# Eight input projections of the second block as three fp32r products of high and low parts

**Profile.** One profiled execution on the slowest core, in us unless ns is written; L12 is line 12 of the kernel. 1 busy time (PEld: TensorE's weight loads), 2 busy tenths in 40 slices (PEclk: granted clock), 3 DMA queues, 4 the chain that ended last, 5 costly groups with the idle time before them and its releaser, 6 DMA issues.

```text
span 2178.3 us, 48286 instructions
## 1 busy us (share of the span) xinstructions
PE 2003.2 (92%) x20926; PEld 1719.2 (79%) x20926; DVE 1246.6 (57%) x2133; ACT 918.2 (42%) x1085; POOL 30.8 (1%) x61
## 2 busy tenths in 40 slices
PE   8999999999999999999999999999999787777776
PEld 7998859889999989988589989999877663443333
DVE  5887868488687557896695796775433210000001
ACT  5554545574556354546464654564422210000001
POOL 0000000000000000000000000000000000000000
PEclk9999999999999999999999999999999898888887
DMA  6564334544455544554434544545775899999996
GB/s 229 181 214 168 136 139 153 179 151 174 166 183 187 203 160 170 211 191 143 149 130 154 184 164 163 186 179 192 268 312 197 334 420 421 422 422 422 422 421 261
DMA packets 71647, 498.90 MB, mean 229 GB/s; under 512 B 8400, under 2 KB 8528, under 8 KB 13120
## 3 DMA queue, kind: packets, MB, share of 16 engines
q1 hardware_dynamic: 66528, 480.75, 57.6%
q0 software_dynamic: 4384, 14.75, 2.0%
q10 hardware_dynamic: 576, 1.05, 0.2%
HBM read 495.37 MB, written 1.15 MB: 228 GB/s over the span
## 4 chain that ended last, share of the span: by engine, by line
PE 68%; DMA 13%; DVE 8%; ACT 5%; SPq 3%; issue 2%; DVEq 0%; ACTq 0%
PE bank L995 27%; PE bank L1000 14%; DMA arena<-stream 12%; SPq L830 3%; PE bank L1237 3%; PE bank L1005 3%; PE bank L983 2%; PE bank L940 2%; PE bank L928 2%; PE bank L1503 2%; DMA ring<-stream 1%; PE bank L1031 1%; PE bank L988 1%; PE bank L1340 1%; PE bank L1213 1%
## 5 line engine op out<-in xcount | busy, mean ns | idle before, releaser
L2475 DVE TENSOR_TENSOR ring_r<-ring,weights_and_u_split 128x2048 fp32r<-128x2048 f32 x88 | 201.5, 2292 | 94.1 <-ACT weights_and_u_split L1876 90.5
L1000 PE MATMUL bank<-weights_and_u_split,ring_r 128*128 128x256 f32 x1880 | 246.3, 283 | 0.0
L1000 PEld LDWEIGHTS bank<-weights_and_u_split,ring_r 128*128 128x128 f32 x1880 | 234.8, 192 | 0.0
L1503 PE MATMUL bank<-arena 128*32 128x256 f32 x1744 | 146.3, 470 | 93.2 <-DMA arena<-stream 92.2
L2810 DVE COPY arena<-bank 128x128 f32<-128x128 f32 x32 | 9.3, 292 | 382.7 <-PE bank L1521 382.7
L995 PE MATMUL bank<-weights_and_u_split,hidden_and_weights_high 128*128 128x256 f32 x1664 | 211.6, 284 | 0.0
L995 PEld LDWEIGHTS bank<-weights_and_u_split,hidden_and_weights_high 128*128 128x128 f32 x1664 | 203.6, 192 | 5.0 <-issue 4.3
L1876 ACT ACTIVATE weights_and_u_split<-ring 128x2048 fp32r<-128x2048 f32 x88 | 167.7, 1908 | 76.6 <-PE bank L1000 38.3
L1503 PEld LDWEIGHTS bank<-arena 128*32 128x32 f32 x1744 | 57.5, 126 | 173.7 <-DMA arena<-stream 139.0
L2475 DVE TENSOR_TENSOR ring_r<-ring,hidden_and_weights_high 128x2048 fp32r<-128x2048 f32 x64 | 146.2, 2287 | 34.6 <-ACT hidden_and_weights_high L1876 34.6
L2076 DVE SCALAR_TENSOR_TENSOR arena<-bank,par,arena 128x255 f32<-128x255 f32 (+1 forms) x272 | 111.3, 475 | 49.8 <-ACT arena L1679 49.8
(11 more groups left out here) (431 smaller groups left out, 3563.7 us busy)
## 6 DMA issues: line engine op xcount, KB each, us to landing
ring<-stream SPq DMA_DIRECT2D x323, 1024.0 KB, 4.9
arena<-stream SPq DMA_DIRECT2D x115, 1024.0 KB, 26.4
u<-stream SPq DMA_DIRECT2D x14, 1024.0 KB, 26.2
arena<-rows_scratch POOLq DMA_DIRECT2D x48, 256.0 KB, 4.2
place_of_rows<-stream SPq DMA_DIRECT2D x2, 1024.0 KB, 6.6
place_of_parameters<-stream SPq DMA_DIRECT2D x2, 1024.0 KB, 7.0
h<-x_d ACTq DMA_DIRECT2D x4, 256.0 KB, 5.5
out<-arena SPq DMA_DIRECT2D x2, 512.0 KB, 2.6
```

The costliest lines, as they stand in the source:

```text
L1000: mm = pe.matmul(bank[:, c * S:(c + 1) * S], wlo[k][:, c * P:(c + 1) * P], yhi[k] if xhi is None else xhi[:, k, :], start=False, stop=(end ...
L1503: mm = pe.matmul(G[0][g:g + 32, 0:S], xe[:, 2 * j + k, a * SLOTS:(a + 1) * SLOTS], w[:, k, g * 8:g * 8 + S], start=(j == k == 0), stop=(j ...
L2475: tt(scan_high_or_low(k, ring_r[:, POS[k] % RING, :]), scan_high_or_low(k, w), high(k).bitcast(F32), ALU.subtract)\
```

**Starting point.**

| | before |
|---|---|
| median of three runs | 2178.26 us |
| profiled execution, its time / its span | 2180.22 / 2178.3 us |
| TensorE busy (of the span) | 2003.2 us (92%) |
| VectorE busy | 1246.6 us (57%) |
| ScalarE busy | 918.2 us (42%) |
| GpSimd busy | 30.8 us (1%) |
| eight input units, the line of their product: first and last start of a product | 1581.3 and 1652.3 us |
| TensorE busy in that line, from 1580 to 1656 us | 57.2 us |
| read from memory | 495.37 MB, 228 GB/s over the span |

**Reference program.**

```python
# second block, for one sequence of 256 tokens and 1024 channels, all in float32
mod = silu(c) @ w_ada + b_ada                  # six vectors of 1024
u = rms_norm(x, norm1_g) * (1 + scale1) + shift1
t = u @ w_in                                   # 1024 x 2048: q, k, v (512 each) and the pooled part (512)
q, k, v, up = split(t, 4)
attn = diff_attention(rope(q), rope(k), v)     # four heads, two softmaxes each
pooled = multiscale_pool(up) @ w_pool * pool_scale
x = x + gate1 * (concat(attn, pooled) @ w_out)
u = rms_norm(x, norm2_g) * (1 + scale2) + shift2
x = x + gate2 * hierarchical_moe(u)            # router, 32 experts, two of them for each token
out = rms_norm(x, final_g)
```

**Modification.** Each of the eight units becomes 48 fp32r products. The high part of the weights goes to one of two buffers in turn: GpSimd copies it for the first unit, ScalarE for the other seven. VectorE writes the low part over the unit in the ring. The modulated input is no longer kept as such: ScalarE writes its high part, VectorE its low part over the unmodulated input. The buffers take space in which expert units 4 to 6 lay (two of them move, one place more is used at that time); these three are loaded only when the last of the eight input units is done, right behind a ring unit (the last of the modulation), and ahead of the four units of the output projection.

```diff
-E_EARLY = 7
+E_EARLY = 4
...
+        WIN_HIGH, U2HI = (96, 72), 80
...
-        ONCE_AT = {2: 64, 3: 72, 4: 80, 5: 88, 6: 96, 7: 32}
+        ONCE_AT = {2: 64, 3: 88, 4: 72, 5: 80, 6: 96, 7: 32}
...
+        def win_parts(k):
+            slot = WIN_AT[k] % RING
+            return ring[:, slot, :], flat_r(WIN_HIGH[k % 2], KC), ring_r[:, slot, :]
...
                 elif second and 5 <= early < E_EARLY + 3:
                     sp.wait_ge(h_new.sem, h_new.at(DEPTH, 0))
                     expert_unit(early - 3)
+                elif second and early == WIN_AT[-1] + RING:
+                    sp.wait_ge(*done2(WIN_AT[-1]))
+                    for e in (4, 5, 6):
+                        expert_unit(e)
...
+                w, high, _ = win_parts(0)
+                pool.wait_ge(whi_ok.sem, whi_ok.at(DEPTH, 0))
+                pool.wait_ge(*landed2(WIN_AT[0]))
+                nc.gpsimd.tensor_copy(high, w).then_inc(whi_ok.sem, 1)
...
-            def gemm2(m, x):
+            def gemm2(m):
                 b, before = use2(m)
-                pe.wait_ge(*landed2(m))
+                nth = WIN_AT.index(m)
+                pe.wait_ge(whi_ok.sem, whi_ok.at(DEPTH, nth + 1))
                 pe.wait_ge(freed[b].sem, before)
-                w = ring[:, m % RING, :].rearrange("p (k m) -> p k m", k=KC)
+                _, whi, wlo = win_parts(nth)
+                whi, wlo = (x.rearrange("p (k m) -> p k m", k=KC) for x in (whi, wlo))
+                uhi = chunks_r(U2HI, KC)
+                if nth == 0:
+                    for part, w in enumerate((whi, wlo)):
+                        if part:
+                            pe.wait_ge(wlo_ok.sem, wlo_ok.at(DEPTH, 1))
+                        for k in range(KC):
+                            if not part:
+                                pe.wait_ge(uhi_ok.sem, uhi_ok.at(DEPTH, k + 1))
+                            for c in range(2):
+                                pe.matmul(G[b][:, c * S:(c + 1) * S], w[:, k, c * P:(c + 1) * P], uhi[:, k, :],
+                                          start=(c == part == k == 0), stop=False, skip_group_check=True)
+                    for k in range(KC):
+                        pe.wait_ge(ulo_ok.sem, ulo_ok.at(DEPTH, k + 1))
+                        for c in range(2):
+                            mm = pe.matmul(G[b][:, c * S:(c + 1) * S], whi[:, k, c * P:(c + 1) * P], u_r[:, k, :],
+                                           start=False, stop=(k == KC - 1), skip_group_check=True)
+                    mm.then_inc(unit_done.sem, 1)
+                    return
+                for c in range(2):
+                    for part, x in enumerate((uhi, u_r)):
+                        for k in range(KC):
+                            pe.matmul(G[b][:, c * S:(c + 1) * S], whi[:, k, c * P:(c + 1) * P], x[:, k, :],
+                                      start=(c == part == k == 0), stop=False, skip_group_check=True)
+                pe.wait_ge(wlo_ok.sem, wlo_ok.at(DEPTH, nth + 1))
                 for c in range(2):
                     for k in range(KC):
-                        if m == WIN_AT[0] and c == 0:
-                            pe.wait_ge(u_ready.sem, u_ready.at(DEPTH, KC + k + 1))
-                        mm = pe.matmul(G[b][:, c * S:(c + 1) * S], w[:, k, c * P:(c + 1) * P], x[:, k, :],
-                                       start=(k == 0), stop=(k == KC - 1))
+                        mm = pe.matmul(G[b][:, c * S:(c + 1) * S], wlo[:, k, c * P:(c + 1) * P], uhi[:, k, :],
+                                       start=False, stop=(k == KC - 1), skip_group_check=True)
                 mm.then_inc(unit_done.sem, 1)
...
+            def win_split(k):
+                act.wait_ge(*landed2(WIN_AT[k]))
+                act.wait_ge(*(done2(WIN_AT[k - 2]) if k >= 2 else (unit_done.sem, B2)))
+                w, high, _ = win_parts(k)
+                act.activation(high, w, ACT.Copy).then_inc(whi_ok.sem, 1)
...
             def modulate2(n):
-                for c in range(KC if n == 2 else 6):
-                    act.wait_ge(ur_ready.sem, ur_ready.at(n - 2, c // 2 + 1))
-                    scale, shift = ((48, 0), (56, 24))[n - 2]
-                    act.activation(u[:, c, :], u[:, c, :], ACT.Identity, scale=mod[:, scale + c:scale + c + 1],
-                                   bias=mod[:, shift + c:shift + c + 1]).then_inc(u_ready.sem, 1)
+                if n == 2:
+                    act.wait_ge(unit_done.sem, B2)
+                    for c in range(KC):
+                        act.wait_ge(ur_ready.sem, ur_ready.at(0, c + 1))
+                        act.activation(chunks_r(U2HI + c, 1)[:, 0, :], u[:, c, :], ACT.Identity,
+                                       bias=mod[:, c:c + 1]).then_inc(uhi_ok.sem, 1)
+                    return
+                for c in range(6):
+                    act.wait_ge(ur_ready.sem, ur_ready.at(1, KC - 4 + c // 2 + 1))
+                    act.activation(u[:, c, :], u[:, c, :], ACT.Identity, scale=mod[:, 56 + c:57 + c],
+                                   bias=mod[:, 24 + c:25 + c]).then_inc(u_ready.sem, 1)
...
             modulate2(2)
             if upto == "ada":
                 return
+            win_split(1)
             win_read(0)
+            win_split(2)
             win_read(2)
+            win_split(3)
             ada_read2(1)
             win_read(4)
+            win_split(4)
             win_read(6)
             ada_read2(2)
             exps(0)
+            win_split(5)
             win_read(7)
             ada_read2(3)
             exps(1)
+            win_split(6)
             win_read(1)
+            win_split(7)
             win_read(3)
             win_read(5)
...
+            def win_low(k):
+                dve.wait_ge(whi_ok.sem, whi_ok.at(DEPTH, k + 1))
+                w, high, low = win_parts(k)
+                tt(low, w, high.bitcast(F32), ALU.subtract).then_inc(wlo_ok.sem, 1)
...
+                if n == 2:
+                    for c in range(KC):
+                        stt(u[:, c, :], h[:, c, :], mod[:, scale + c:scale + c + 1], rstd[:, 1, 0, :], ALU.mult, ALU.mult)\
+                            .then_inc(ur_ready.sem, 1)
+                    for c in range(KC):
+                        dve.wait_ge(uhi_ok.sem, uhi_ok.at(DEPTH, c + 1))
+                        stt(u_r[:, c, :], u[:, c, :], mod[:, shift + c:shift + c + 1], chunks_r(U2HI + c, 1)[:, 0, :].bitcast(F32),
+                            ALU.add, ALU.subtract).then_inc(ulo_ok.sem, 1)
                     return
...
             norm2(1, "fin1_g", None)
+            win_low(0)
...
+            win_low(1)
+            win_low(2)
             rope(0, 0)
+            win_low(3)
             rope(2, 1)
             ada_keep2(1)
+            win_low(4)
             values_kept(0)
             maxima(0)
             weights(0)
             ada_keep2(2)
+            win_low(5)
             maxima(1)
             pool_means()
+            win_low(6)
             ada_keep2(3)
             turned(0)
             rope(1, 2)
+            win_low(7)
             weights(1)
             turned(1)
```

More of the change, by code:

```diff
@@ L266, in program @@
         as_r, at = {}, 0
-        for name, first, n in (("hidden_low", 0, 42), ("scan_weights_high", 42, 16), ("weights_and_u_split", 58, 40), ("hidden_and_weights_high", 102, 28)):
+        for name, first, n in (("hidden_low", 0, 42), ("scan_weights_high", 42, 16), ("weights_and_u_split", 58, 46), ("hidden_and_weights_high", 104, 26)):
             if first > at:
@@ L323, in program @@
         HID, FT, PLE, PLG = 8, (98, 100), 42, 50
-        WHI, UHI, HIDHI = (58, 66, 74), 82, 102
+        WHI, UHI, HIDHI = (58, 66, 74), 82, 104
         WHI1, ULO1 = (106, 114, 122), 90
@@ L1258, in win @@
             def win(j):
-                gemm2(win_unit(j), u)
+                gemm2(win_unit(j))
             def rope_turn(j):
@@ L1415, in _ @@
                     if i == 0:
-                        pe.wait_ge(u_ready.sem, u_ready.at(DEPTH, 2 * KC + k + 1))
+                        pe.wait_ge(u_ready.sem, u_ready.at(DEPTH, KC + k + 1))
                     for g in QUARTERS:
@@ L2674, in _ @@
             norm2(3, 56, 24)
-            dve.wait_ge(ur_ready.sem, ur_ready.at(1, 4))
-            dve.wait_ge(u_ready.sem, u_ready.at(DEPTH, 2 * KC + 6))
+            dve.wait_ge(ur_ready.sem, ur_ready.at(1, KC - 4 + 4))
+            dve.wait_ge(u_ready.sem, u_ready.at(DEPTH, KC + 6))
             for c in (6, 7):
```

**After the run.** New time over old: 1.0038, so close to no change.

The changed kernel took 2183.41 us, the median of eight runs (2181.15 to 2188.11), against 2177.89 us for the kernel before (eight runs, 2171.52 to 2179.71): a ratio of 1.0038, 95% interval 1.0023 to 1.0052, so slower. Runs of one kernel lie up to 7 or 8 us apart. The profiled execution took 2181.59 us with a span of 2179.7 us, 1.4 us above the span before (2178.3 us), and hides the loss: it came to the end of the first block, where nothing was changed, 6.8 us earlier.

The account below looks back on a forecast made before the run. TensorE was taken as the path through the input units, saturated transfers once the experts run. 10 us from products less 1.3, 5 and 3 gave about 1 us faster: 2177.5 us, with 2170.5 to 2182.0 holding it 8 times in 10.

Parts of the forecast that it names:

- A unit in fp32r: Input units on TensorE: 48 fp32r records take 5.75 us, against 6.9 to 7.2 us for a plain float32 unit.
- The first unit: First input unit: still waits for eight single chunks from ScalarE then VectorE, gains nothing; 1.3 us off the sum.
- the second head's weights: Three VectorE subtractions between that head's scores and weights, about 6.9 us; TensorE then waits 4 to 5 us.
- the wait at the output projection: Before the output projection: its first weights land 13 to 14 us after the last input unit, a wait of about 3 us.
- the queue: Behind the last input unit: a ring unit and three expert units, 4 MB or about 10 us, ahead of output-projection weights.
- the sum: Whole kernel: 10 us gained less 1.3 less 5 less 3, about 1 us faster.
- The last input unit: End of the input products on TensorE: about 3 us earlier than before.
- 10 us back from the products: Input products on TensorE: 1.15 to 1.45 us given back a unit, about 10 us in all.
- the wait on VectorE: TensorE waiting for the second head's weights behind VectorE's subtractions: 4 to 5 us, entered as 5 in the sum.
- the end follow the first expert: Once experts run, transfers are saturated at 421 GB/s, so time saved ahead of the first expert counts fully.
- the strongest way to the other side: First unit also held up by GpSimd's copy or the subtraction ahead of the norm, queue costing 5 us: 2183 us.

**Why the prediction was wrong.**

**What decided it.** The forecast was 2177.5 us (2170.5 to 2182.0), about 1 us faster; 2183.41 was measured. The kernel became slower (ratio 1.0038, 1.0023 to 1.0052) because three expert units of 1 MB were put into the transfer queue ahead of the output projection's weights. TensorE then stood 6.0 us before the output projection, and the first 16 records of that projection took 6.61 us, at half the clock for most of it, instead of 3.65. Two runs show that this is the cause: the kernel before with nothing but the three loads made late took 2185.40 us against 2176.81 (ratio 1.0049), with a wait of 6.2 us and the same 6.63 us behind it; the changed kernel with the loads put behind those weights took 2177.37 us (ratio 1.0005), with no such wait and 3.65 us.

**Right: products, and where VectorE would hurt.** A unit in fp32r was to take 5.75 us; a unit that nothing disturbs took 5.76. The first unit was to gain nothing, and it did not. TensorE was to wait 4 to 5 us for the second head's weights, because VectorE's subtractions stand ahead of them; it waited 3.8 us.

**Wrong: the wait at the output projection was to be half of what came.** The prediction named the queue, and priced it at a wait of 3 us: the projection had begun 10.3 us after the last input unit, and its weights were to land 13 to 14 us after it. They landed 16.3 us after it, and the wait was 6.0. The five units up to and with the awaited one are 5.24 MB, about 12.4 us at 421 GB/s, which left one microsecond or so for the rest. But a unit that was issued into an idle queue already took 4.7 us from issue to landing, some 2.2 more than its 2.5 us at the full rate. And from 1645 us until the awaited unit had landed, the queue had moved about 6.2 MB (7.8 us at 206 GB/s, 5.0 at 421, 5.95 at 417), nearly one unit more than those five, or 2.3 us at that rate. So the unit counted as landed about 2.3 us after the queue had moved as many bytes as the five hold. Whether units issued behind it took a share of the rate is not shown: the last of the eight units in the queue, with nothing behind it, also landed only at 1671.0 us, some 2 us after the transfers had moved about 8.3 of their 8.4 MB (1669.0 us). The Trainium skill (DMA: Bandwidth & Descriptors, Queues, rings and completion order) says that each transfer engine consumes the descriptors of a ring in their order, with no barrier between the data of one and the next; the eight units here landed in the order of their issue, which agrees with the first, and no run here shows the second.

**Wrong: the clock was not in the sum.** TensorE did nothing from 1657.80 to 1663.75 us; the granted clock was 0.64 in that stretch, 0.50 in the next 3.3 us (1.2 GHz) and 0.61 in the 3.3 us after. That cost another 2.7 us on the way from there to the first expert (59.39 us against 56.70, counted from the first product of the output projection on, so without the wait). The Trainium skill (TensorE: Matmul & The Clock Gate, What's actually happening) calls the throttled state the default and says that activity releases it; the trace agrees, 0.50 behind the pause and 1.00 from 1670 us on. A wait on TensorE here costs its own length and the slow work behind it. The queue that was priced at 3 us thus cost 8.7.

**Wrong: the eight units gave nothing back.** The last input unit was to end about 3 us earlier: 10 us back from the products, less 1.3 for the first unit and 5 for the wait on VectorE. From the first input product to the end of the last it took 71.57 us against 71.37. TensorE's busy time in that stretch fell from 71.37 to 66.28 us, and 5.3 us of new waits took it all: 3.8 for the second head's weights, 1.0 for a read by ScalarE that stands behind its copy of a high part, 0.5 for a low part; the last two were at nothing in the forecast. The busy time itself fell by 5.1 and not by 8 to 9 us, in part because work ran slow in two places. The first unit took 8.1 us, at a granted clock of 0.79, where the first two units together took 14.4 before. And behind the wait of 3.8 us the granted clock was 0.58: the first 32 products of the last unit took 4.45 us, and 5.25 in the run with the loads put behind, against 3.83 us where the wait was short; the transposes and rotation ahead of them took 2.5 us, against 1.3 before. VectorE was late by more than the three subtractions between the second head's scores and its weights: the first of them waited for a high part whose unit landed only at 1616.4 us, and held the maxima of the second head's scores until 1620.5 us, though these scores were done at 1616.4. With the last subtraction moved behind the weights (and the loads behind) the stretch took 68.21 us and the kernel 2172.80 us, ratio 0.9982: about 3 us of the gain were there, and the order of work on VectorE had eaten them.

**A number that fits by chance.** As the strongest way to the other side the prediction named 2183 us, and 2183.41 came. But that way had GpSimd's copy or the subtraction ahead of the norm hold up the first unit, and the queue cost 5 us. The copy was over at 1561.3 us and the subtraction at 1572.3, while the first product, at 1575.9, waited for the norm; the queue cost 8.7.

**The sum.** Of the 10.3 us by which the way from the first block's end to the first expert grew (162.17 against 151.90), 6.0 are the wait for the weights, 2.7 the half clock behind it, 0.2 the input units. The remaining 1.35 us lie ahead of the first input product; they appear in the other three runs too (with the loads put behind, in plain float32 with the loads late, and with the subtraction moved), with a granted clock of 0.89 in all four there and 1.00 in the one profile of the kernel before. They are therefore not the price of the split; what set that clock stays open. The median grew by 5.5 us and not by 10.3. Part of the difference shows behind the first expert, where the changed kernel needed 456.5 us against 458.6, though the forecast had the end follow the first expert; the five profiles differ there by up to 2.7 us (455.9 to 458.6), which is not assigned to anything. The rest is not assigned either: the first block, where nothing was changed, ended 6.8 us apart in these two profiles, so one profile of each cannot place it.

**What to carry to other kernels.**

When a buffer is given up for a time, ask what the refill will stand in front of: transfers that nobody needed for 75 us (the first expert began at 1723.2 us, the loads went out at 1647.8), put ahead of weights that were needed in 10, made the kernel slower by 0.38% (0.23 to 0.52); put behind them they cost nothing that these runs can tell from noise. A cheaper product is worth only what the engines that prepare it leave: if its preparation goes into the fixed order of an engine that TensorE waits for, place each piece behind the result that is awaited first. And price a wait on TensorE with the slow work behind it, here 6.0 us of wait and 2.7 more.

**What the runs showed of the hardware that was not expected.**

- In a pause of 6 us TensorE's granted clock fell to 0.50; the 16 records behind it took 6.61 and 6.63 us in two kernels, against 3.65 at the full clock. A pause of 3.8 us was followed by 4.45 and 5.25 us for 32 fp32r products, one of 1.6 us by 3.83, at a granted clock of 1.00.
- GpSimd's copy of 128x2048 float32 to fp32r took 1.90 us by the profile, as long as ScalarE's (1.92) and less than VectorE's subtraction of the same size (2.29).
- One megabyte took 4.7 us from issue to landing when it was issued into an idle queue, and 10.9 and 11.1 us behind four others that were issued 4 to 5.4 us before it. Eight such units landed in the order of their issue, and the last of them landed some 2 us after nearly all of its bytes had moved.
